# Squares of each norm added by VectorE in bf16 before TensorE sums them over partitions

## What was changed

The eight tiles of squares of a norm half are added by VectorE, in place and in bf16, with five adds: 0+1, 2+3, (0+1)+(2+3), 4+5 and 6+7. Three matmuls then sum tiles 0, 4 and 6. A new semaphore d_sq counts the adds. The lines also place the adds in VectorE's order: between x_out 3 to 5 and 7 to 8, around x_out 15, after x_ff 8, 10 and 11, around x_ff 15, and in layer 0 before the first adaLN tiles and before the copies of q.

```diff
--- before.py
+++ after.py
@@ -345,6 +345,7 @@
         d_xo = sig("d_xo", per=16)
         d_hf, d_xf = sig("d_hf", per=64), sig("d_xf", per=16)
         d_fin = sig("d_fin")
+        d_sq = sig("d_sq", per=20)
 
         a_sc = sig("a_sc")
         a_ev = sig("a_ev", per=len(A_EV), head=4)
@@ -384,6 +385,9 @@
         def scan_tile(s):
 
             return s // 2 if s % 2 == 0 else NT - 1 - s // 2
+
+        SUMS = ((0, 1), (2, 3), (0, 2), (4, 5), (6, 7))
+        SUMMED = ((0, 2), (4, 3), (6, 4))
 
         def fm_tile(n, h):
 
@@ -623,18 +627,18 @@
 
             def mean_square(l, w, h):
                 ps = tile(("ms", l, w, h), a_ln.at(l, w * 2 + h))
-                for c in range(KC):
-                    q.wait_ge(a_sq.at(l, w * 16 + h * 8 + c))
-                    m = mm(ps, ones_mean_bf[:], sq_t[c], c == 0, c == KC - 1)
+                for c, k in SUMMED:
+                    q.wait_ge(d_sq.at(l, w * 10 + h * 5 + k))
+                    m = mm(ps, ones_mean_bf[:], sq_t[c], c == 0, c == 6)
                 m.then_inc(p_sq.sem, 1)
 
             def mean_square_by_tokens(h):
 
                 ps = tile(("ms", depth, 0, h), a_ln.at(depth, h))
-                for c in range(KC):
-                    q.wait_ge(a_sq.at(depth, h * 8 + c))
+                for c, k in SUMMED:
+                    q.wait_ge(d_sq.at(depth, h * 5 + k))
                     for t in range(4):
-                        m = mm(ps[:, t:t + 1], sq_t[c][:, t * 128:(t + 1) * 128], ones_mean_bf[:, 0:1], c == 0 and t == 0, c == KC - 1 and t == 3)
+                        m = mm(ps[:, t:t + 1], sq_t[c][:, t * 128:(t + 1) * 128], ones_mean_bf[:, 0:1], c == 0 and t == 0, c == 6 and t == 3)
                 m.then_inc(p_sq.sem, 1)
 
             def proj_fm(l, st, wkey, done, tiles):
@@ -1247,6 +1251,15 @@
                     q.wait_ge(a_u.at(l, k - 2) if k > 1 else a_u.at(l - 1, k + 30))
                 tt(xn_t[c % 2], x_fm[:, c, half(h)], rs_t[h], ALU.mult).then_inc(d_xn.sem, 1)
 
+            def squares_summed(l, w, h, *ks):
+                for k in ks:
+                    a, b = SUMS[k]
+                    if k == 2:
+                        q.wait_ge(d_sq.at(l, w * 10 + h * 5 + 1))
+                    else:
+                        q.wait_ge(a_sq.at(l, w * 16 + h * 8 + b))
+                    tt(sq_t[a], sq_t[a], sq_t[b], ALU.add).then_inc(d_sq.sem, 1)
+
             def y_copies(first):
                 for i in range(first, first + 8, 2):
                     t, cg = YT[i]
@@ -1265,6 +1278,7 @@
             q.wait_ge(consts.pre(7))
             v_.tensor_copy(out=ident_bf[:], in_=ident[:])
             v_.tensor_scalar(out=keepS[:], in0=keep[:], scalar1=1.0 / SHIFT, scalar2=None, op0=ALU.mult).then_inc(d_init.sem, 1)
+            squares_summed(0, 0, 0, 0, 1, 2, 3, 4)
             for k in range(4):
                 for n in (2 * k, 2 * k + 1):
                     ng, p = ADA0[n]
@@ -1282,6 +1296,7 @@
                     copies(0, "kf", p_kf, fm(kf_fm), (0, 2), lambda i: KSC)
                     for t in range(4, NT):
                         x_copy(t, d_x1)
+                    squares_summed(0, 0, 1, 0, 1, 2, 3, 4)
                     copies(0, "q", p_q, fm(q_fm), (0, 2))
                     for k in range(2):
                         norm(0, 0, 1, 2 * k)
@@ -1547,12 +1562,18 @@
 
                 for i in range(10):
                     x_out(i)
+                    if 3 <= i <= 5:
+                        squares_summed(l, 1, 0, i - 3)
+                    if 7 <= i <= 8:
+                        squares_summed(l, 1, 0, i - 4)
                 for c in range(KC):
                     norm(l, 1, 0, c)
                     if c % 2:
                         x_out(10 + c // 2)
                 x_out(14)
+                squares_summed(l, 1, 1, 0, 1, 2)
                 x_out(15)
+                squares_summed(l, 1, 1, 3, 4)
                 hidden(0)
                 norm(l, 1, 1, 0)
                 norm(l, 1, 1, 1)
@@ -1572,6 +1593,10 @@
                     ada_AB(l + 1, 0, d_mod.pre(ADA_N[l + 1, 3]))
                 for i in range(13):
                     x_ff(i)
+                    if i == 8:
+                        squares_summed(l + 1, 0, 0, 0, 1, 2)
+                    if i in (10, 11):
+                        squares_summed(l + 1, 0, 0, i - 7)
                     if i in ADA_FF2[l]:
                         ada(*ADA_FF2[l][i])
                 if l + 1 < depth:
@@ -1583,7 +1608,9 @@
                     x_ff(13)
                     y_copies(0)
                 x_ff(14)
+                squares_summed(l + 1, 0, 1, 0, 1, 2)
                 x_ff(15)
+                squares_summed(l + 1, 0, 1, 3, 4)
 
             y_copies(8)
```

## What the kernel has to compute

```python
def rmsnorm(x, g):
    x32 = x.astype(jnp.float32)
    y = x32 * lax.rsqrt(jnp.mean(x32 * x32, axis=-1, keepdims=True) + EPS)
    return (y * g.astype(jnp.float32)).astype(x.dtype)

# trunk_layer, DEPTH = 4 times, D_MODEL = 1024
u = rmsnorm(x, g_norm1) * (1 + sc1) + sh1
proj = u @ w_in
... # three branches (pooling, chunk gating, mLSTM), gated and summed to merged
x = x + gt1 * (merged @ w_out)
u2 = rmsnorm(x, g_norm2) * (1 + sc2) + sh2
x = x + gt2 * (jnp.square(jax.nn.relu(u2 @ w_ff1)) @ w_ff2)
# at the end, on both streams
y = rmsnorm(x, g_final)
```

## Where the time went without the edit

| | |
|---|---|
| time, median of 3 runs | 2199.2 us (2198.8 to 2200.27) |
| span of the profiled execution, slowest core | 2194.2 us (other cores from 2188.8) |
| TensorE busy | 2116.0 us, 96% |
| VectorE busy | 995.2 us, 45% |
| ScalarE busy | 754.0 us, 34% |
| TensorE's share of the chain that ended last | 81% |
| granted TensorE clock, mean of a core | 0.992 to 0.993 |

### Profiler output for the unedited kernel

One profiled execution on the slowest core, in us unless ns is written; L12 is line 12 of the kernel. 1 busy time (PEld: TensorE's weight loads), 2 busy tenths in 40 slices (PEclk: granted clock), 3 DMA queues, 4 the chain that ended last, 5 costly groups with the idle time before them and its releaser, 6 DMA issues.

```text
span 2194.2 us, 35948 instructions; the slowest of 8 cores (2188.8 to 2194.2 us)
## 1 busy us (share of the span) xinstructions
PE 2116.0 (96%) x12500; PEld 1039.7 (47%) x12500; DVE 995.2 (45%) x2035; ACT 754.0 (34%) x1511; POOL 219.9 (10%) x420
## 2 busy tenths in 40 slices
PE   4999999999999999999999999999999999999998
PEld 2554444444454444444445544444444544444445
DVE  1387755221248785421136867532023877642111
ACT  3345425320235432531043442443013444253102
POOL 1001110111101000111100100011110100000100
PEclk7999999999999999999999999999999999999999
DMA  9638794888535554599723844477872383435512
GB/s 185 116 114 158 118 170 79 144 151 148 94 66 134 118 88 86 87 160 154 134 49 97 174 83 85 84 116 143 148 128 49 121 149 69 72 67 89 93 35 77
DMA packets 75950, 243.17 MB, mean 111 GB/s; under 512 B 10240, under 2 KB 11776, under 8 KB 75776
## 3 DMA queue, kind: packets, MB, share of 16 engines
q0 software_dynamic: 59904, 213.02, 55.5%
q1 hardware_dynamic: 15872, 27.85, 4.2%
HBM read 422.31 MB, written 12.65 MB: 198 GB/s over the span
## 4 chain that ended last, share of the span: by engine, by line
PE 81%; DVE 8%; issue 5%; DMA 4%; ACT 2%; DVEq 0%; POOL 0%; SPq 0%; ACTq 0%; POOLq 0%
PE psum L614 81%; DVE s_C L1201 2%; DMA s_arena<-x 1%; DMA s_wslot<-w_in 1%; DMA s_wslot<-w_ada 1%; DVE s_ftiles L1201 1%; DVE s_p0t L1201 1%; DVE s_arena L1208 1%; ACT s_u_fm L950 0%; ACT s_arena L950 0%; DVE s_vw_ext L1201 0%; DVE s_C L1204 0%; ACT L950 0%; DVEq L93 0%; DVE s_arena L1204 0%
## 5 line engine op out<-in xcount | busy, mean ns | idle before, releaser
L614 PE MATMUL psum<-s_u_fm,s_wslot 128*128 128x512 bf16 x4352 | 988.9, 380 | 21.0 <-DMA s_wslot<-w_in 12.4
L614 PEld LDWEIGHTS psum<-s_u_fm,s_wslot 128*128 128x128 bf16 x4352 | 418.1, 98 | 505.7 <-issue 33.3
L614 PE MATMUL psum<-s_arena,s_wslot 128*128 128x512 bf16 x2048 | 479.8, 379 | 0.0
L614 PEld LDWEIGHTS psum<-s_arena,s_wslot 128*128 128x128 bf16 x2048 | 199.1, 98 | 237.5 <-issue 0.8
L1204 DVE SCALAR_TENSOR_TENSOR s_x_fm<-psum,s_modfm,s_x_fm 128x512 f32<-128x512 f32 x128 | 95.3, 750 | 421.5 <-PE psum L614 421.5
L950 ACT ACTIVATE s_ftiles<-psum 128x512 f32<-128x512 f32 x224 | 133.6, 597 | 376.0 <-PE psum L614 375.9
L950 ACT ACTIVATE s_tmpb<-psum 128x512 bf16<-128x512 f32 x256 | 151.7, 596 | 270.7 <-PE psum L614 269.7
L614 PE MATMUL psum<-s_wslot,s_u_fm 128*128 128x512 bf16 x1024 | 232.8, 379 | 0.0
L950 ACT ACTIVATE s_ftiles<-s_x_fm 128x512 bf16<-128x512 f32 x108 | 63.5, 621 | 302.1 <-DVE s_x_fm L1204 302.1
L950 ACT ACTIVATE s_arena<-psum 128x512 bf16<-128x512 f32 x144 | 83.7, 593 | 197.4 <-PE psum L614 197.1
L614 PEld LDWEIGHTS psum<-s_wslot,s_u_fm 128*128 128x128 bf16 x1024 | 98.2, 98 | 108.3
(11 more groups left out here) (140 smaller groups left out, 1724.0 us busy)
## 6 DMA issues: line engine op xcount, KB each, us to landing
s_wslot<-w_in POOLq DMA_DIRECT2D x104, 512.0 KB, 8.2
s_wslot<-w_ff POOLq DMA_DIRECT2D x104, 512.0 KB, 7.0
s_wslot<-w_ada POOLq DMA_DIRECT2D x96, 512.0 KB, 10.4
s_wslot<-poolm POOLq DMA_DIRECT2D x36, 512.0 KB, 5.3
s_wslot<-w_branch POOLq DMA_DIRECT2D x24, 512.0 KB, 8.5
s_arena<-w_ff POOLq DMA_DIRECT2D x24, 512.0 KB, 14.8
c_out<-s_Cout SPq DMA_DIRECT2D x32, 258.0 KB, 7.7
s_wslot<-w_out POOLq DMA_DIRECT2D x16, 512.0 KB, 7.5
```

The lines of the kernel that those rows point to most:

```text
L614: return t_.matmul(out, lhsT=lhsT, rhs=rhs, start=start, stop=stop)
```

## On the chip

Change in run time: -0.78%.

With the change the kernel takes 2183.39 us against 2199.55 us before, medians of 8 runs each, so 16.2 us less. It is 0.9922, with a 95% interval of 0.9906 to 0.9937: 17.2 us less, between 13.9 and 20.7. The forecast was 2183.4 us.

The account below looks back on a forecast made before the run. The prediction took TensorE to set the time around every norm: 14 halves x 1.08 = 15.1 us, plus about 0.5 to 1 us in the final norm, gave 2183.4 us, between 2180.5 and 2188.0.

Parts of the forecast that it names:

- The price of a matmul: In TensorE's stream around the norms: near 0.216 us each, so five fewer save 1.08 us per norm half.
- the adds cost nothing: On VectorE, idle over half of the time: five bf16 adds of 425 ns, some 2.1 us per half.
- The rival that the forecast named: Adds ahead of residual adds in VectorE's queue wait for ScalarE's squares; TensorE loses over 1 us per half: 2200 us.
- the last sum of the second norm's first half is ready in time: Second norm, first half: last add ends near 880.20 us, TensorE needs it near 880.56; tight but holds.
- TensorE's own work sets the time around every norm: Around every norm: TensorE, busy for 96% of the span, runs through the mean square into the next tiles without pause.
- the steps behind a mean square follow its end: Behind each mean square: the steps follow its end as before, so their waits do not grow.
- most of the second half of layer 0 would not pay: Layer 0, second half: TensorE already waits 1.4 us for a square and the add comes on top.
- the first half of layer 0 pays nothing: Layer 0, first half: no gain, since TensorE waits for weights there anyway.
- The final norm: In the final norm: about 0.5 to 1 us more saved, as its one-column matmuls fall too.
- 14 halves: Norm halves counted as paying, of 16, both of layer 0's first norm left out: 14 x 1.08 = 15.1 us.

## Looking back

### Why the prediction came out right, and where its steps did not

The main cause: taking five of eight matmuls out of each norm half shortens the way from the start of the mean square to the next matmul on TensorE from 1.73 to 0.65 us, 1.08 us in each of 15 halves; the final norm adds 0.92 us. Fourteen of these halves and the final norm can be followed to the end of the kernel: 15.1 + 0.9 = 16.0 us. The fifteenth, in layer 0, stands ahead of a stretch that differs by 5 us and more from core to core. Measured were 2199.55 us before and 2183.39 us after, medians that differ by 16.2 us; the ratio of 0.9922 makes it 17.2 us, between 13.9 and 20.7, which holds the sum with that half and without it.

- The price of a matmul, 0.216 us by the pace of the stream and not the 379 ns that each row shows, was right: 5 x 0.216 = 1.08 us was measured in every one of the 15 halves. The Trainium skill, TensorE: Matmul & The Clock Gate, section "Back-to-back issue gap", puts the distance of single matmuls at N / 2.4 + 2.5 ns, 216 ns for 512 columns, and that in a stream of weight loads and matmuls at 131 ns. In this stream, with a weight load for each matmul, the trace shows 216 ns.
- That the adds cost nothing was right: with three matmuls and no adds at all the ratio was 0.9919 against 0.9922. The rival that the forecast named, adds that wait in VectorE's queue for squares and make TensorE wait over a microsecond in each half, did not come: TensorE waits for a sum only in the first half of layer 0 (4.5 and 0.7 us). The Trainium skill, VectorE: DVE Perf Modes, section "Why `tensor_reduce` can't reduce along partition axis", says that VectorE's lanes have no path across partitions; so its adds can merge tiles, and the sum over features stays on TensorE, in three matmuls here. No run here tries it the other way.
- That the last sum of the second norm's first half is ready in time was right, and it was less tight than forecast. The forecast put the sum 0.36 us ahead of its matmul; in the same layer it was ready 0.80 us ahead, and in every layer 0.59 us ahead of the load of the matmul's operand. The rows that the forecast read are of layer 1, the one layer of four in which the kernel before added tile 8 to x 0.35 us late. With that add placed one output tile later TensorE waited 0.90 us for it, and the mean square took 1.81 us for 0.65 in each layer.
- That TensorE's own work sets the time around every norm was wrong for four of the 15 halves. Behind the second half of each second norm TensorE waits for u_fm, the scaled input of the ff1 matmuls: 0.81 + 0.33 us in layer 1, before and after the change. The path there runs from the mean square over Ln, Exp, the multiplication by x and the scaling to the first ff1 tiles of that half. With five idle matmuls put back behind the ready signal in all 15 halves, 11.9 us came back and not 16.2, uncertain by about 4 us. The trace is sharper: these four halves kept their gain, since the matmuls fell into the wait, and the ten others from the second norm of layer 0 on lost it, 10.9 us together. So 4.3 us of the gain come from the earlier mean square and 10.8 us are TensorE's time. The sum was the same because the removed matmuls stood ahead of the signal and so lay on both paths, and because the steps behind a mean square follow its end, as the forecast had said.
- That most of the second half of layer 0 would not pay, because TensorE already waited 1.4 us for a square there, had a wrong reason: that wait belongs to the first half. The wait list named the tile and not the half. The second half's mean square fell from 1.73 to 0.65 us like the others. Whether this 1.08 us reaches the end is open: layer 0's second norm started at 348.9 us before, mean of the cores, and at 349.3 to 350.5 us in the four kernels with three matmuls in that second half and nothing put back behind them, one execution of each. To leave this half out may have been right, but by luck.
- That the first half of layer 0 pays nothing was right. Its mean square ends about 0.5 us later with the adds, but the second half starts at 73.7 us with eight matmuls there, with three and adds, or with three and no adds.
- The final norm was put at 0.5 to 1 us and gave 0.92. The forecast counted 14 halves, 15.1 us, and so came to 2183.4 us, where 2183.39 were measured. That the two agree to the last digit is luck, with an interval of some 3 us to either side and one half whose worth no run shows.

### What to carry to other kernels

A matmul in a dense stream is priced by the stream's pace, not by its row's duration (here 0.216 and 0.379 us), and an accumulation over partitions on a saturated TensorE can be made shorter by adding tiles on an idle engine first, if each add ends before the matmul that reads it: here 0.59 us of slack made it free, and one tile later cost 1.16 us at that place. Work ahead of a ready signal counts on two paths, the engine's own and that of whoever waits; idle instructions put back behind the signal tell which of them is the limit at each place. A wait in a list for the whole kernel has to be looked up in the timeline before it is put down to one stage.

### What the runs showed of the hardware

Around the first mean square TensorE waits for squares and then for weights, and its granted clock falls from 1.0 to 0.5, so from 2.4 to 1.2 GHz. With eight matmuls in that first mean square, paced by the squares, the clock fell at 25.16 us, mean of the cores, in the wait for weights behind it. With three, which stand behind a wait of 4.0 us for the sums, it fell at 20.5 us, where that wait ends (the first of the three is loaded at 20.56 us). The windows of two kernels show it (us, busy us of TensorE's matmuls, its weight loads, VectorE, ScalarE and GpSimd, granted clock, DMA share, GB/s). The kernel with eight there:

```profile
15.00:25.00 10.00, 5.45 (x56) 3.33 (x56) 1.38 (x7) 7.85 (x13) 1.80 (x4) 1.00 1.00 155
```

The kernel with three there and TensorE's time put back elsewhere:

```profile
15.00:25.00 10.00, 4.57 (x65) 3.14 (x63) 3.50 (x11) 7.37 (x13) 1.35 (x3) 0.67 1.04 159
```

The earlier fall cost nothing that can be measured: the mean square of layer 0's second half starts at 73.67 us in the one and at 73.76 us in the other. The DMA engines are full in this stretch (shares of 1.00 and 1.04).
